# Stick heads: scores copied out of PSUM first, the two heads of a pair in one instruction, an inclusive scan

### Which function is being tuned?

```python
def stick_breaking_attention(q, k, v):
    scale = HEAD_DIM_2 ** -0.5
    ...
    def block(i):
        qb = lax.dynamic_slice_in_dim(q, i * Q_BLOCK, Q_BLOCK, axis=2)
        q_pos = i * Q_BLOCK + jnp.arange(Q_BLOCK)
        past = (q_pos[:, None] - k_pos[None, :]) > 0
        z = jnp.einsum('bhqd,bhkd->bhqk', qb, k).astype(jnp.float32) * scale
        log_beta = jax.nn.log_sigmoid(z)
        log_keep = jnp.where(past, jax.nn.log_sigmoid(-z), 0.0)
        tail = lax.cumsum(log_keep, axis=3, reverse=True) - log_keep
        a = jnp.where(past, jnp.exp(log_beta + tail), 0.0)
        return jnp.einsum('bhqk,bhkd->bhqd', a.astype(v.dtype), v)
```

### What was edited?

A block's scores are copied from PSUM to SBUF by ScalarE right after the product, and the copy frees the bank. From there on both heads go through one instruction of twice the width, out of SBUF: Abs, Exp and Ln into a second buffer (`soft`, two of them, by the parity of the block), and `max(z, 0) + soft` on VectorE. The subtraction `z - softplus(z)` is left out; the scan is done in place, its result at a key holds that key's own softplus too, and this inclusive sum is subtracted from the scores `z`.

```diff
+        self.soft = [self.SOFT[:, 768 * (q % 2):768 * (q % 2) + 2 * CAUSAL_W[q]] for q in range(QT)]
...
 # ScalarE, scores(u, q)
-            e.activation(m.causal[a][q], m.sb[a][:, 0:w], ACT.Abs).then_inc(*c.up("soft", ("soft_abs", u, q, a)))
-        t = m.both[q]
-        e.wait_ge(*c.at("soft_abs", u, q, 1))
-        e.activation(t, t, ACT.Exp, scale=-1.0).then_inc(*c.up("soft", ("soft_exp", u, q)))
+            e.activation(m.causal[a][q], m.sb[a][:, 0:w], ACT.Copy).then_inc(*c.up("soft", ("sb_free", u, q, a, 0)))
+        t, soft = m.both[q], m.soft[q]
+        if q >= 2 or u:
+            e.wait_ge(*c.at("less_tail", *((u, q - 2) if q >= 2 else (u - 1, q + 2))))
+        e.wait_ge(*c.at("sb_free", u, q, 1, 0))
+        e.activation(soft, t, ACT.Abs).then_inc(*c.up("soft", ("soft_abs", u, q)))
+        e.wait_ge(*c.at("soft_abs", u, q))
+        e.activation(soft, soft, ACT.Exp, scale=-1.0).then_inc(*c.up("soft", ("soft_exp", u, q)))
         e.wait_ge(*c.at("soft_exp", u, q))
-        e.activation(t, t, ACT.Ln, bias=m.ONEB[:, :]).then_inc(*c.up("soft", ("soft", u, q)))
+        e.activation(soft, soft, ACT.Ln, bias=m.ONEB[:, :]).then_inc(*c.up("soft", ("soft", u, q)))
...
 # VectorE, stick_weights(u, q)
-        e.memset(m.INC[:, :, w:w + 1], 0.0).then_inc(*c.up("stick"))
         e.wait_ge(*c.at("soft", u, q))
-        for a in range(2):
-            e.scalar_tensor_tensor(m.SP[:, a, 0:w], m.sb[a][:, 0:w], 0.0, m.causal[a][q], ALU.max, ALU.add).then_inc(
-                *c.up("stick", ("sp", u, q, a)))
-        for a in range(2):
-            e.wait_ge(*c.at("sp", u, q, a))
-            e.tensor_tensor(m.causal[a][q], m.sb[a][:, 0:w], m.SP[:, a, 0:w], ALU.subtract).then_inc(
-                *c.up("stick", ("sb_free", u, q, a, 0)))
-        e.wait_ge(*c.at("sb_free", u, q, 1, 0))
-        last = m.SP[:, :, w - P:w]
+        e.scalar_tensor_tensor(sp, t, 0.0, sp, ALU.max, ALU.add).then_inc(*c.up("stick", ("sp", u, q)))
+        e.wait_ge(*c.at("sp", u, q))
+        last = by_head(sp)[:, :, w - P:w]
...
         for a in range(2):
-            sp, inc = m.SP[:, a, 0:w][:, ::-1], m.INC[:, a, 0:w][:, ::-1]
-            e.tensor_tensor_scan(inc, sp, sp, 0.0, ALU.add, ALU.bypass).then_inc(*c.up("stick", ("tail", u, q, a)))
+            back = sp[:, a * w:(a + 1) * w][:, ::-1]
+            e.tensor_tensor_scan(back, back, back, 0.0, ALU.add, ALU.bypass).then_inc(
+                *c.up("stick", ("tail", u, q, a)))
         e.wait_ge(*c.at("tail", u, q, 1))
-        e.tensor_tensor(both, both, m.INC[:, :, 1:w + 1], ALU.subtract).then_inc(*c.up("stick", ("less_tail", u, q)))
+        e.tensor_tensor(t, t, sp, ALU.subtract).then_inc(*c.up("stick", ("less_tail", u, q)))
```

More of the change, by code:

```diff
@@ L389, in __init__ @@
         self.turnedc = [self.FR, self.FL2]
-        self.SP = self.SOFT[:, 0:2 * S].rearrange("p (a n) -> p a n", a=2)
-        self.INC = self.SOFT[:, 2 * S:2 * S + 1032].rearrange("p (a n) -> p a n", a=2)
+        self.soft = [self.SOFT[:, 768 * (q % 2):768 * (q % 2) + 2 * CAUSAL_W[q]] for q in range(QT)]
         free = N_AUX2
@@ L1894, in stick_weights @@
         w = CAUSAL_W[q]
-        both = m.both[q].rearrange("p (a n) -> p a n", a=2)
+        t, sp = m.both[q], m.soft[q]
+        by_head = lambda ap: ap.rearrange("p (a n) -> p a n", a=2)
         twice = lambda ap: ap.unsqueeze(1).to_broadcast([P, 2, P])
[L1897 to L1900, removed]
-        e.memset(m.INC[:, :, w:w + 1], 0.0).then_inc(*c.up("stick"))
-        e.wait_ge(*c.at("soft", u, q))
-        for a in range(2):
-            e.scalar_tensor_tensor(m.SP[:, a, 0:w], m.sb[a][:, 0:w], 0.0, m.causal[a][q], ALU.max, ALU.add).then_inc(
-                *c.up("stick", ("sp", u, q, a)))
-        for a in range(2):
-            e.wait_ge(*c.at("sp", u, q, a))
-            e.tensor_tensor(m.causal[a][q], m.sb[a][:, 0:w], m.SP[:, a, 0:w], ALU.subtract).then_inc(
-                *c.up("stick", ("sb_free", u, q, a, 0)))
-        e.wait_ge(*c.at("sb_free", u, q, 1, 0))
-        last = m.SP[:, :, w - P:w]
+        e.wait_ge(*c.at("soft", u, q))
+        e.scalar_tensor_tensor(sp, t, 0.0, sp, ALU.max, ALU.add).then_inc(*c.up("stick", ("sp", u, q)))
+        e.wait_ge(*c.at("sp", u, q))
+        last = by_head(sp)[:, :, w - P:w]
         e.tensor_tensor(last, last, twice(m.AUX[:, AUX2["s01"]:AUX2["s01"] + P]), ALU.mult).then_inc(
@@ L1915, in stick_weights @@
         for a in range(2):
-            sp, inc = m.SP[:, a, 0:w][:, ::-1], m.INC[:, a, 0:w][:, ::-1]
-            e.tensor_tensor_scan(inc, sp, sp, 0.0, ALU.add, ALU.bypass).then_inc(*c.up("stick", ("tail", u, q, a)))
+            back = sp[:, a * w:(a + 1) * w][:, ::-1]
+            e.tensor_tensor_scan(back, back, back, 0.0, ALU.add, ALU.bypass).then_inc(
+                *c.up("stick", ("tail", u, q, a)))
         e.wait_ge(*c.at("tail", u, q, 1))
-        e.tensor_tensor(both, both, m.INC[:, :, 1:w + 1], ALU.subtract).then_inc(*c.up("stick", ("less_tail", u, q)))
+        e.tensor_tensor(t, t, sp, ALU.subtract).then_inc(*c.up("stick", ("less_tail", u, q)))
         e.wait_ge(*c.at("less_tail", u, q))
-        end = both[:, :, w - P:w]
+        end = by_head(t)[:, :, w - P:w]
         e.tensor_tensor(end, end, twice(m.AUX[:, AUX2["sneg"]:AUX2["sneg"] + P]), ALU.add).then_inc(
```

### What did one profiled run look like?

One profiled execution on the slowest core, in us unless ns is written; L12 is line 12 of the kernel. 1 busy time (PEld: TensorE's weight loads), 2 busy tenths in 40 slices (PEclk: granted clock), 3 DMA queues, 4 the chain that ended last, 5 costly groups with the idle time before them and its releaser, 6 DMA issues.

```text
span 2633.6 us, 29134 instructions
## 1 busy us (share of the span) xinstructions
PE 2524.2 (96%) x11087; PEld 1934.1 (73%) x11087; DVE 1387.8 (53%) x2484; ACT 921.1 (35%) x1567; POOL 166.1 (6%) x128
## 2 busy tenths in 40 slices
PE   8999999999999999999998999998788989899999
PEld 6666788778888776667886888886455556788887
DVE  5666555465545556664555555445555443555532
ACT  3344322342232324443223322223444543333321
POOL 0010000111110000000001111100000000000000
PEclk9999999999999999999999999999889867999999
DMA  4222233323334322213332333342212111233332
GB/s 145 64 65 64 73 120 121 112 75 119 120 118 133 109 80 65 65 57 96 120 120 72 112 120 120 118 140 81 66 40 69 49 33 41 80 96 97 99 114 91
DMA packets 67209, 242.15 MB, mean 92 GB/s; under 512 B 7510, under 2 KB 7766, under 8 KB 67072
## 3 DMA queue, kind: packets, MB, share of 16 engines
q1 hardware_dynamic: 65088, 234.44, 28.1%
q0 software_dynamic: 832, 3.75, 0.4%
q10 hardware_dynamic: 1152, 2.10, 0.2%
HBM read 238.12 MB, written 2.13 MB: 91 GB/s over the span
## 4 chain that ended last, share of the span: by engine, by line
PE 91%; DVE 4%; ACT 2%; issue 2%; DMA 0%; POOLq 0%; POOL 0%; SPq 0%; DVEq 0%; ACTq 0%
PE bank L468 27%; PE bank L470 26%; PE bank L469 26%; PE bank L555 2%; PE bank L578 2%; PE bank L721 2%; PE bank L567 1%; PE bank L485 1%; PE bank L736 1%; PE bank L759 1%; PE bank L508 1%; ACT WH L877 1%; DVE WL L1351 1%; PE bank L655 0%; DVE SCR L1580 0%
## 5 line engine op out<-in xcount | busy, mean ns | idle before, releaser
L468 PE MATMUL bank<-HH,WH 128*128 128x512 f32 x2088 | 874.6, 419 | 32.4 <-DVE HL L1377 24.4
L470 PE MATMUL bank<-HH,WL 128*128 128x512 f32 x2088 | 823.6, 394 | 0.0
L469 PE MATMUL bank<-HL,WH 128*128 128x512 f32 x2088 | 823.3, 394 | 0.0
L1351 DVE TENSOR_TENSOR WL<-WR,WH 128x1024 fp32r<-128x1024 f32 x393 | 489.0, 1245 | 377.6 <-ACT WH L877 377.4
L877 ACT ACTIVATE WH<-WR 128x1024 fp32r<-128x1024 f32 x393 | 414.4, 1055 | 640.5 <-PE bank L470 549.6
L468 PEld LDWEIGHTS bank<-HH,WH 128*128 128x128 f32 x2088 | 397.6, 190 | 177.8 <-issue 100.8
L469 PEld LDWEIGHTS bank<-HL,WH 128*128 128x128 f32 x2088 | 398.5, 191 | 89.2 <-issue 16.5
L470 PEld LDWEIGHTS bank<-HH,WL 128*128 128x128 f32 x2088 | 397.3, 190 | 85.9
L468 PE MATMUL bank<-FH,WH 128*128 128x512 f32 x528 | 206.6, 391 | 0.0
L470 PE MATMUL bank<-FH,WL 128*128 128x512 f32 x528 | 205.7, 390 | 0.0
L469 PE MATMUL bank<-FL,WH 128*128 128x512 f32 x528 | 205.5, 389 | 0.0
(11 more groups left out here) (291 smaller groups left out, 2803.1 us busy)
## 6 DMA issues: line engine op xcount, KB each, us to landing
WR<-in_weights SPq DMA_DIRECT2D x441, 512.0 KB, 3.5
xT<-in_x SPq DMA_DIRECT2D x8, 256.0 KB, 6.5
out_x<-xT ACTq DMA_DIRECT2D x8, 256.0 KB, 3.8
WINN<-bias_vectors POOLq DMA_DIRECT2D x1, 1824.0 KB, 7.2
STRIP<-bias_vectors POOLq DMA_DIRECT2D x1, 1024.0 KB, 7.1
AUX<-in_aux SPq DMA_DIRECT2D x1, 768.0 KB, 8.8
AUX<-in_aux POOLq DMA_DIRECT2D x1, 384.5 KB, 3.5
STRIP<-bias_vectors POOLq DMA_DIRECT2D x1, 256.0 KB, 4.8
```

What stands on the lines that cost most here:

```text
L468: e.matmul(bank, hi, xh, start=first and k == 0, stop=False)
L469: e.matmul(bank, hi, xl, start=False, stop=False)
L470: mm = e.matmul(bank, lo, xh, start=False, stop=last and k == nk - 1)
L1351: e.tensor_tensor(m.WL[:, r, :, :], m.WR[:, r, :, :], m.WH[:, s, :, :].bitcast(F32), ALU.subtract).then_inc(*c.up("split_lo", ("lo", n)))
```

### What were the times without the change?

| | |
|---|---|
| median of three runs | 2634.32 us (2634.18 to 2635.32) |
| the profiled execution: its own time | 2635.46 us |
| the profiled execution: its span | 2633.6 us, mean granted TensorE clock 0.967 |
| TensorE busy over the span | 2524.2 us, 96% |
| VectorE, ScalarE busy over the span | 1387.8 us (53%), 921.1 us (35%) |
| chain that ended last | PE 91%, DVE 4%, ACT 2% |
| stick stage, 1826 to 1946 us: TensorE, VectorE, ScalarE busy | 94.13, 70.92, 53.18 us of 120 |
| stick stage: granted clock | 0.84 |

### Did it help?

The edit saved 0.63% of the run time.

The changed kernel takes 2617.60 us (median of four runs, 2617.14 to 2618.23), the kernel before 2634.25 us (2632.38 to 2635.32): 16.65 us less, ratio 0.9937 with a 95% interval of 0.9922 to 0.9952. In two of the experiments further down two executions each took some 17 us less than the others of the same kernel, at a mean granted clock of 0.977 to 0.979 instead of 0.967 to 0.973; none of those was traced, so experiments are compared by the lengths of stages in their traces, and by medians beside them.

The account below looks back on a forecast made before the run. The prediction took TensorE to bound the kernel nearly everywhere, with its losses in the stick stage going straight into the end. Its terms, 13.8 + 5 - 4, took about 15 us off 2634, giving 2619 us, range 2609 to 2628 us.

Parts of the forecast that it names:

- 13.8 us of waits for a bank: Stick stage: TensorE's next scores wait four times for a bank VectorE's subtraction frees last; nearly all 13.8 us should go.
- about 5 us of lower clock: Stick stage: about 20 matmuls behind those four waits return from 0.63 to 0.40 us, saving an estimated 5 us.
- longer waits at the units' first turns: Stick stage: TensorE's two waits for the last block's weights, 10.3 us, grow by a guessed 4 us.
- the way from the last block's scores to its weights: Stick stage: chain loses the subtraction, 2 x 0.48 us, gains an Abs, 0.74 us; about as long as before.
- a way to more: Stick stage: more than the net gain comes if VectorE's shorter program also brings the weights forward; no size given.
- ScalarE might become the pacemaker: Stick stage: ScalarE held before the new Abs, no wait saved, 5.9 us of passes added, 2640 us; slower given 0.05.

### Why was the prediction right in its sum, and where its steps were off?

The prediction said 2619 us, in a range of 2609 to 2628; measured were 2617.6, against 2634.25 before. The cause of the gain, as the runs show it: the score banks are released by ScalarE's copy and no longer by VectorE, so TensorE stops less often and its matmuls spend less time at the lower clock; and the subtraction that VectorE no longer does brings the weights forward. With the bank's release alone put back to VectorE the kernel took 2629.5 us, with the subtraction alone put back 2624.9 us, and with the early copy as the only change 2625.6 us. Neither part alone gives the 16.6 us. Of the 18.3 us between the two traces 3.2 lie in a later stage, that of the diff heads, whose program is the same; their cause is not shown.

Point by point, in the stick stage (from the first scores of the stick heads to the first scores of the next kind), which went from 97.4 to 83.7 us; heads go by units of two, each with four blocks, and at a unit's first turn TensorE transposes its finished weights:

- That 13.8 us of waits for a bank would go: right, none is left.
- That about 5 us of lower clock would go with them, some 20 of the 128x512 matmuls of the matrix products at 0.23 us each: right in size, by luck in part. TensorE's busy time fell by 5.4 us at the same matmuls and the granted clock rose from 0.82 to 0.86. The 19 long ones (0.55 us or more) behind the four waits did go, but 13 stand now behind the waits ahead of a projection's sum of squares, where there had been 1, so all in all 31 became 23; about half of the 5.4 us came from the scores' own matmuls, 10.0 us before and 7.2 after. This term was taken as a supplement and is the core of what the release gives: with the early copy as the only change, busy time fell by 7.6 us and time without work by 2.5.
- That about 4 us would come back as longer waits at the units' first turns: the term was mis-sized and stood at the wrong place. With the early copy alone 10.8 of the 13.8 us came back, 3.8 at the turns and 7.0 ahead of the sum of squares for a projection's norm; the squares need VectorE's copy of the projection, which comes behind the weights of a block. In the changed kernel the turns wait 10.1 us in sum, as before (10.3), and the squares 6.5 us instead of 0.9: 5.6 came back.
- That the way from the last block's scores to its weights is as long as before, a dropped subtraction against an added Abs: true of the chain, but this step failed in the changed kernel. From the start of these scores to the first unit's turn it took 13.7 us before and 13.6 us with the release alone put back to VectorE, but 15.1 us in the changed kernel and 17.3 us with the early release kept and the subtraction put back. When the scores come early, it is not one block's chain that counts: in the first unit VectorE is busy from the second block to the last with one pause of 0.72 us, and the subtraction of each block, 0.69, 0.96 and 1.23 us when put back, stands in that row. Putting it back lengthened the stage by 3.8 us, of which time without work rose by 6.1 and busy time fell by 2.3. The prediction had named this only as a way to more.
- That ScalarE might become the pacemaker (2640 us): it did not, but its added pass isn't free. Without Abs the first unit's turn came 1.5 us earlier in the stage and the stage was 3.3 us shorter, 2.6 of them busy time of TensorE at a higher granted clock.
- Not forecast: the diff stage, with the same program, was 3.2 us shorter (89.4 to 86.2), with TensorE's busy time 4.5 us lower and its granted clock 0.92 instead of 0.87. It was 86.1 us in a second trace of the changed kernel and 86.2 us in the one without Abs, 88.2 us with the release put back to VectorE, and 89.2 and 89.5 us with the subtraction put back and with the copy alone. The difference is where the lower clock falls: of the stage's 162 matmuls of that kind 41 lasted 0.55 us or longer before and 23 after. Behind its third wait for a bank, 1.33 us long in both, eight did before and none after. What in the run-up decides on that was not tested.

So the sum came out near for a partly wrong reason: more was given back than the 4 us assumed, and the shorter VectorE program and the clock in a later stage made up for it; the latter is luck. In the stick stage alone: -13.8 for the banks, +5.6 at the squares, -0.2 at the turns and -5.4 of busy time, -13.8 us by the parts and 13.75 by the stage's length.

On the release itself, the Trainium skill, "Perfetto Trace Analysis", section Matmuls, wants independent matmul groups to rotate through different PSUM banks so that the evacuation of one overlaps the next group's matmuls. No run here rotates banks; the copy at once had the same end for two fixed banks, where 13.8 us of waits became none.

### What carries over to other kernels?

Freeing a buffer early can move a wait to the next thing that the slow consumer delivers: of the 13.8 us of waits, 5.6 came back so here, and 10.8 with the consumer's program unshortened. Ask what that is and how long its engine's backlog is, not only how long one item's chain is. Where TensorE waits a few microseconds several times, count the stretch at the lower clock behind each wait too: with the early copy alone TensorE stood still 2.5 us less in the stage and was busy 7.6 us less for the same matmuls, with fewer waits, the longest of 9.9 us instead of 5.5. The shorter consumer comes on top of the early release: 3.8 us of the stage here.

### What did the runs show of the hardware?

After a standstill of 3.8 us TensorE's 128x512 matmuls started 0.43 us apart, in the same place without the wait 0.23 us apart: the lower of the two levels, 1.2 GHz, against the upper, 2.4 GHz. How many of them ran at the lower level did not go by the length of the wait ahead of them: ten behind 3.84 us and none behind 2.46 us in the kernel before, nine behind 3.40 us in the changed kernel, two behind 9.88 us with the early copy alone. At the same program the granted clock of the diff stage was 0.87 in three kernels, 0.90 in one and 0.92 in two, worth 3 us between the ends, and stayed the same when the changed kernel was traced again.

Pairing two heads into one VectorE instruction saved little: the last block's max-add took 1.29 us as two instructions of 512 elements, since the second started 0.60 us after the first, and 1.22 us as one of 1024, so 0.07 us less. The subtractions of 512 and 1024 elements took 0.69 and 1.23 us. The Trainium skill, "VectorE: DVE Perf Modes", section "The TRN2 errata", gives (N+151)/0.96 ns for an fp32 tensor_tensor of N elements, 691 ns at 512 and by estimate 1224 ns at 1024, and has a fixed cost paid by each instruction. The trace agrees on the single subtractions; of the formula's fixed part, by estimate 0.16 us, the second of two max-adds back to back shows 0.07 us.
